# The first norm's reciprocal moved behind the projections, the bias load and the table store split, in a two-block forward pass

## The diff under test

- x is turned as loaded. The reciprocal root is applied later, to the projection's result: for blocks that hold features on partitions, as a row `RROW` of 256 values, the same on every partition, made by scaling the identity on VectorE and one product with ones; for blocks that hold tokens on partitions (values), as a scale for each partition.
- The squares and the root of x move from before the first product into slots 5 to 7. `scale_half(0, ...)` is gone.
- The second half of x is loaded behind the first two weight tiles, no longer ahead of them.
- `project_out` of the 8 feature blocks and of the mixed block goes from ScalarE to VectorE; the 3 value blocks stay on ScalarE.
- The bias's columns 0 to 127 repeat its columns 256 to 383 and are no longer loaded; the addition of the bias becomes two instructions except for the fox mixer.
- The table is stored in two steps: 8 of its 24 rows at first, the other 16 after the first bias has landed.
- The table's product moves from before the first product to slot 0.

```diff
@@ sync @@
-            for i in range(4):
-                z, half = i % 2, slice(D // 2 * (i // 2), D // 2 * (i // 2) + D // 2)
-                sp.dma_start(X[:, z, half], x_tok[:, z, half]).then_inc(S(f"x_loaded{i}"), 16)
+            def x_half(i):
+                for z in range(2):
+                    half = slice(D // 2 * i, D // 2 * i + D // 2)
+                    sp.dma_start(X[:, z, half], x_tok[:, z, half]).then_inc(S(f"x_loaded{2 * i + z}"), 16)
             sp.dma_start(IDN[:, :], a["ident"]).then_inc(S("ident_loaded"), 16)
+            x_half(0)
             for b in range(B_WOUT):
                 for j in range(4):
                     weight_tile(b, j, rows(a["w_in"], j * 4 * P, P * CH_AT[b], P * block_chunks(b)))
+                    if b == 0 and j == 1:
+                        x_half(1)
@@ gpsimd @@
-            pool.dma_start(tab_dram[:, :, 0:TABW], TAB[:, None, :].to_broadcast([24, SKEW, TABW])).then_inc(S("tab_stored"), 16)
+            pool.dma_start(tab_dram[0:8, :, 0:TABW], TAB[0:8, None, :].to_broadcast([8, SKEW, TABW])).then_inc(S("tab_stored"), 16)
...
             def load_bias(h0):
-                for off, col, n in ((255, 0, P), (127, P, T)):
-                    for p0 in range(0, P, SKEW):
-                        skew = bass.AP(tensor=tab_dram.tensor, offset=h0 * SKEW * (TABW + 1) + off - p0,
-                                       ap=[[TABW, SKEW], [SKEW * (TABW + 1), HEADS], [1, n]])
-                        pool.dma_start(BX[p0:p0 + SKEW, :, col:col + n], skew).then_inc(S("bias_loaded"), 16)
+                for p0 in range(0, P, SKEW):
+                    skew = bass.AP(tensor=tab_dram.tensor, offset=h0 * SKEW * (TABW + 1) + 127 - p0,
+                                   ap=[[TABW, SKEW], [SKEW * (TABW + 1), HEADS], [1, T]])
+                    pool.dma_start(BX[p0:p0 + SKEW, :, P:P + T], skew).then_inc(S("bias_loaded"), 16)
...
+            pool.wait_ge(S("bias_loaded"), 64)
+            pool.dma_start(tab_dram[8:24, :, 0:TABW], TAB[8:24, None, :].to_broadcast([16, SKEW, TABW])).then_inc(S("tab_stored"), 16)
             pool.wait_ge(S("cmp_z"), 2)
...
                 if u in (U_DIL - 1, U_MOBA - 1):
                     pool.wait_ge(S("logits_ready"), u + 1)
+                    pool.wait_ge(S("tab_stored"), 32)
                     load_bias(16 if u == U_DIL - 1 else 8)
@@ scalar @@
-            root_table()
-            for i in range(4):
-                act.wait_ge(S(f"x_loaded{i}"), 16)
-                tb, half = i % 2, slice(D // 2 * (i // 2), D // 2 * (i // 2) + D // 2)
-                squares(0, tb, i // 2, X[:, tb, half], Y[:, tb, half])
-            root(0)
             hi(0, None, 0)
...
+            def values_out(b):
                 act.wait_ge(S("unit_used"), count(b + 1, None, UPB))
+                act.wait_ge(S("rstd"), 1)
+                for z in range(2):
+                    ins = act.activation(PJ[:, CH_AT[b]:CH_AT[b] + 4, P * z:P * z + P],
+                                         G[b % 2][:, z, :].rearrange("p (j e) -> p j e", j=4), ACT.Copy, scale=RST[:, 0, z:z + 1])
                 ins.then_inc(gemm_read(b)[0], 1)
...
-                        project_out(b)
+                        if b in V_BLOCKS:
+                            values_out(b)
+                    if s in (5, 6):
+                        x0_squares(s - 5)
+                    if s == 7:
+                        root(0)
@@ vector @@
-            dve.wait_ge(S("tab_mm"), 1)
-            dve.tensor_tensor(TAB[:, :], PB[0][0:24, 0:TABW], TADD[:, :], ALU.add).then_inc(S("tab_ready"), 1)
-            dve.wait_ge(S("sq"), SQ0[0] + 4)
-            sum_parts(0, 2)
-            inverse_root(0)
-            for i in range(4):
-                scale_half(0, i)
-                if i == 1:
-                    lo(0, None, 0)
+            lo(0, None, 0)
...
+            def rstd_diagonals():
+                dve.wait_ge(S("sq"), SQ0[0] + 4)
+                sum_parts(0, 2)
+                inverse_root(0)
+                for tb in range(2):
+                    ins = dve.tensor_scalar(GROW[:, P * tb:P * tb + P], IDN[:, :], RST[:, 0, tb:tb + 1], None, ALU.mult)
+                ins.then_inc(S("rstd_diag"), 1)
+
+            def rstd_row():
+                dve.wait_ge(S("rstd_mm"), 1)
+                dve.tensor_copy(RROW[:, :], PB[3][:, 0:T]).then_inc(S("rstd_row"), 1)
+                dve.wait_ge(S("rstd_row"), 1)
+
+            def project_out(b):
+                n, first = block_chunks(b), CH_AT[b]
+                m = 2 if b == V_HALF else n
+                dve.wait_ge(S("unit_used"), count(b + 1, None, UPB))
+                if b == 3:
+                    dve.wait_ge(S("cmp_mm"), 2)
+                ins = dve.tensor_tensor(PJ[:, first:first + m, :], gview(b % 2, m), RROW[:, None, :].to_broadcast([P, m, T]), ALU.mult)
+                if b == V_HALF:
+                    for z in range(2):
+                        ins = dve.tensor_scalar(PJ[:, first + 2:first + 4, P * z:P * z + P],
+                                                G[b % 2][:, 1, T * z:T * z + T].rearrange("p (j e) -> p j e", j=2),
+                                                RST[:, 0, z:z + 1], None, ALU.mult)
+                ins.then_inc(gemm_read(b)[0], 1)
...
+                elif kind == "fox":
+                    dve.scalar_tensor_tensor(e, ps[:, :, 0:384], SCALE, add, ALU.mult, ALU.add).then_inc(S("logits_ready"), 1)
                 else:
-                    dve.scalar_tensor_tensor(e, ps[:, :, 0:384], SCALE, add, ALU.mult, ALU.add).then_inc(S("logits_ready"), 1)
+                    dve.scalar_tensor_tensor(e[:, :, 0:P], ps[:, :, 0:P], SCALE, add[:, :, T:3 * P], ALU.mult, ALU.add)
+                    dve.scalar_tensor_tensor(e[:, :, P:3 * P], ps[:, :, P:3 * P], SCALE, add[:, :, P:3 * P], ALU.mult, ALU.add)\
+                       .then_inc(S("logits_ready"), 1)
...
+                    if s == 0:
+                        tables()
+                    if s == 7:
+                        rstd_diagonals()
+                    if s == 8:
+                        rstd_row()
+                        project_out(0)
+                    if s % UPB == UPB - 1 and s > UPB and s // UPB not in V_BLOCKS:
+                        project_out(s // UPB)
@@ tensor @@
+            def turn_first(j):
+                bank(j % 3, "tok_lo", TURN0[0] + j + 1)
+                for tb in range(2):
+                    pe.wait_ge(S(f"x_loaded{2 * (j // 4) + tb}"), 16)
+                for cc in range(2):
+                    for tb in range(2):
+                        ins = pe.transpose(PB[j % 3][:, T * cc + P * tb:T * cc + P * tb + P],
+                                           X[:, tb, T * j + P * cc:T * j + P * cc + P], IDN[:, :])
+                ins.then_inc(S("turned"), 1)
+
             pe.wait_ge(S("ones_ready"), 1)
-            keep_busy(1, 11)
-            pe.wait_ge(S("tab_in_loaded"), 48)
-            pe.matmul(bank(0, "tab_ready", 1)[0:24, 0:TABW], REL[:, :], ONEHOT[:, :], start=True, stop=True).then_inc(S("tab_mm"), 1)
-            keep_busy(1, 7)
+            keep_busy(1, 13)
             pe.wait_ge(S("ident_loaded"), 16)
             for j in range(3):
-                turn_full(0, j, "tok_lo")
+                turn_first(j)
...
+            def rstd_row():
+                pe.wait_ge(S("rstd_diag"), 1)
+                pe.matmul(bank(3, "rstd_row", 1)[:, 0:T], ONE[:, 0:P], GROW[:, 0:T], start=True, stop=True).then_inc(S("rstd_mm"), 1)
...
                 half(1)
                 if s + 3 < 8:
-                    turn_full(0, s + 3, "tok_lo")
+                    turn_first(s + 3)
+                if s == 0:
+                    tables()
+                if s == 8:
+                    rstd_row()
```

More of the change, by code:

```diff
@@ L99 @@
 TURN0 = {0: 0, 2: 8, 3: 16, 5: 24, 6: 32}
-SCALED0 = {0: 0, 2: 4, 3: 8, 5: 16, 6: 24}
+SCALED0 = {2: 0, 3: 4, 5: 12, 6: 20}
 SQ0 = {0: 0, 2: 4, 3: 0, 4: 8, 5: 16, 6: 24, 7: 32}
@@ L227, in program @@
         OA = at("att_o", 67 * K, [P, 4, T])
+        RROW = at("rstd_row", 71 * K, [P, T])
         X2 = at("cmp_x2", A0 + 65 * K, [P, 2, T])
@@ L239, in program @@
         TADD = at("tab_add", A0 + 49 * K, [24, TABW])
-        TAB = at("tab", A0 + 51 * K, [24, TABW])
+        TAB = at("tab", 78 * K + 512, [24, TABW])
         REL = at("rel", A0 + 53 * K, [NBUCKETS, 24])
@@ L724, in _, with x0_squares @@
             hi(0, None, 3)
+            def x0_squares(half):
+                for tb in range(2):
+                    act.wait_ge(S(f"x_loaded{2 * half + tb}"), 16)
+                    cols = slice(D // 2 * half, D // 2 * half + D // 2)
+                    squares(0, tb, half, X[:, tb, cols], Y[:, tb, cols])
             def softmax(u):
@@ L1253, in _, with tables @@
             lo(0, None, 3)
+            def tables():
+                dve.wait_ge(S("tab_mm"), 1)
+                dve.tensor_tensor(TAB[:, :], PB[3][0:24, 0:TABW], TADD[:, :], ALU.add).then_inc(S("tab_ready"), 1)
```

(37 more changed lines are left out.)

## The computation

```python
def rmsnorm(x, g):
    xf = x.astype(jnp.float32)
    y = xf * lax.rsqrt(jnp.mean(xf * xf, axis=-1, keepdims=True) + EPS)
    return (y * g.astype(jnp.float32)).astype(x.dtype)
...
def hybrid_mixer(h, w_in, w_out, ...):
    # h @ w_in is cut into q, k, v of four mixers (5920 columns)
    # attention: softmax(q k^T * hd**-0.5 + bias_tab[t5_bucket(distance)]) v, causal, 256 keys at most
    # mixers a (compressed, selected, window), b (moba), d (dilated) use rel_bias; c (fox) has its own
...
def first_block(x, w_in, w_out, ...):
    h = rmsnorm(x, g_mix_pre[l])
    mix = hybrid_mixer(h, w_in[l], w_out[l], ...)
    x = x + rmsnorm(mix, g_mix_post[l])
    h2 = rmsnorm(x, g_mlp_pre[l])
    y = jnp.square(jax.nn.relu(h2 @ w_up[l])) @ w_down[l]
    x = x + rmsnorm(y, g_mlp_post[l])
```

## Baseline

| | |
|---|---|
| median of 3 runs | 2734.1 us (2732.14 to 2736.05) |
| profiled execution, its own time | 2733.16 us |
| its span in the trace | 2731.0 us |
| mean granted TensorE clock | 0.993 |
| TensorE (PE) busy | 2673.3 us, 98% |
| VectorE (DVE) busy | 1836.7 us, 67% |
| ScalarE (ACT) busy | 1318.5 us, 48% |
| GpSimd (POOL) busy | 283.6 us, 10% |

### Its profile

One profiled execution on the slowest core, in us unless ns is written; L12 is line 12 of the kernel. 1 busy time (PEld: TensorE's weight loads), 2 busy tenths in 40 slices (PEclk: granted clock), 3 DMA queues, 4 the chain that ended last, 5 costly groups with the idle time before them and its releaser, 6 DMA issues.

```text
span 2731.0 us, 42581 instructions
## 1 busy us (share of the span) xinstructions
PE 2673.3 (98%) x18128; PEld 2431.1 (89%) x18128; DVE 1836.7 (67%) x2145; ACT 1318.5 (48%) x1720; POOL 283.6 (10%) x265
## 2 busy tenths in 40 slices
PE   8899999999999999999999999998999999999998
PEld 8688886898998998988999999998899898898996
DVE  4555556599999777777667967667776545545455
ACT  4455454444443443466874336665454344444443
POOL 1132331000000000010100211110000000000010
PEclk9999999999999999999999999999999999999999
DMA  9445453477777787786567744455766555555553
GB/s 294 145 149 174 131 182 131 162 252 267 279 257 288 263 291 270 284 320 224 151 195 267 259 129 149 146 170 201 266 241 227 186 188 187 190 185 196 185 185 123
DMA packets 287037, 572.85 MB, mean 210 GB/s; under 512 B 9799, under 2 KB 28526, under 8 KB 286529
## 3 DMA queue, kind: packets, MB, share of 16 engines
q1 hardware_dynamic: 280736, 548.69, 58.9%
q0 software_dynamic: 6112, 21.45, 2.7%
HBM read 566.30 MB, written 3.27 MB: 209 GB/s over the span
## 4 chain that ended last, share of the span: by engine, by line
PE 86%; DVE 5%; ACT 4%; DMA 3%; issue 1%; POOL 1%; SPq 0%; DVEq 0%; ACTq 0%
PE p_gemm L1917 46%; PE p_gemm L1965 30%; PE p_gemm L1943 3%; DVE w_lo L1159 2%; DMA w_raw<-in_w_in 1%; ACT w_hi L669 1%; PE p_b L2090 1%; PE p_b L1985 1%; PE p_b L2121 1%; DVE ada_w L1193 1%; PE p_b L2028 1%; PE p_b L2281 1%; PE p_b L2290 1%; PE p_b L2345 1%; PE p_b L2179 1%
## 5 line engine op out<-in xcount | busy, mean ns | idle before, releaser
L1159 DVE TENSOR_TENSOR w_lo<-w_raw,w_hi 128x1024 fp32r<-128x1024 f32 (+1 forms) x864 | 1064.6, 1235 | 755.5 <-ACT w_hi L669 754.3
L669 ACT ACTIVATE w_hi<-w_raw 128x1024 fp32r<-128x1024 f32 (+1 forms) x864 | 897.0, 1040 | 1262.9 <-PE p_gemm L1917 712.1
L1917 PE MATMUL p_gemm<-h_hi,w_hi 128*128 128x256 f32 x2928 | 833.2, 285 | 7.4 <-DVE h_lo L1222 3.4
L1917 PE MATMUL p_gemm<-h_lo,w_hi 128*128 128x256 f32 x2928 | 824.3, 282 | 0.0
L1917 PE MATMUL p_gemm<-h_hi,w_lo 128*128 128x256 f32 x2928 | 824.3, 282 | 0.0
L1917 PEld LDWEIGHTS p_gemm<-h_hi,w_hi 128*128 128x128 f32 x2928 | 553.6, 189 | 15.5 <-issue 6.0
L1917 PEld LDWEIGHTS p_gemm<-h_lo,w_hi 128*128 128x128 f32 x2928 | 554.0, 189 | 0.4
L1917 PEld LDWEIGHTS p_gemm<-h_hi,w_lo 128*128 128x128 f32 x2928 | 553.6, 189 | 0.0
L1965 PE MATMUL p_gemm<-w_hi,a_hi 128*128 128x512 f32 x1024 | 400.6, 391 | 0.0
L1965 PE MATMUL p_gemm<-w_hi,a_lo 128*128 128x512 f32 x1024 | 398.8, 389 | 0.0
L1965 PE MATMUL p_gemm<-w_lo,a_hi 128*128 128x512 f32 x1024 | 398.5, 389 | 0.0
(11 more groups left out here) (352 smaller groups left out, 2526.8 us busy)
## 6 DMA issues: line engine op xcount, KB each, us to landing
w_raw<-in_w_mlp SPq DMA_DIRECT2D x128, 1024.0 KB, 5.1
w_raw<-in_w_in SPq DMA_DIRECT2D x108, 1024.0 KB, 5.3
ada_w<-in_w_ada SPq DMA_DIRECT2D x96, 1024.0 KB, 5.3
w_raw<-in_w_up SPq DMA_DIRECT2D x64, 1024.0 KB, 7.9
w_raw<-in_w_down SPq DMA_DIRECT2D x64, 1024.0 KB, 8.6
w_raw<-in_w_out SPq DMA_DIRECT2D x32, 1024.0 KB, 5.3
w_raw<-in_w_in SPq DMA_DIRECT2D x36, 768.0 KB, 4.6
cmp_w<-in_phi_w POOLq DMA_DIRECT2D x2, 2048.0 KB, 21.1
```

Source lines behind the costliest of these rows:

```text
L669: act.activation(WH[:, s % 4, :, 0:n], RAW[:, s // 2, 2 * (s % 2):2 * (s % 2) + 2, 0:n], ACT.Copy)\
L1159: dve.tensor_tensor(WL[:, s % 4, :, 0:n], RAW[:, s // 2, 2 * (s % 2):2 * (s % 2) + 2, 0:n], WH[:, s % 4, :, 0:n].bitcast(F32), ALU.subtrac ...
L1917: ins = pe.matmul(dst, w[:, s % 4, kk, cols], x[:, k, :], start=k == 0 and m % 2 == 0 and i == 0, stop=k == KC - 1 and i == 2, skip_group_ ...
```

## Timing with the edit

Run time stayed within half a per cent, down by 0.19%.

The changed kernel takes 2729.31 us (median of 22 runs, 2725.66 to 2731.79) against 2735.11 us of the kernel before, measured beside it (22 runs, 2730.90 to 2737.16). The ratio is 0.9981, 95% interval [0.9975, 0.9987]: 5.2 us or 0.19% faster. The profiled execution took 2727.94 us, with a span of 2726.1 us and a mean granted clock of 0.994.

A forecast was written before the change was run, and what follows sets the result against it. TensorE was taken as busy nearly throughout, waiting in the first 75 us on the first product's chain, then on full DMA engines. Removing 1.3 MB was to give 5 to 5.5 us, taken in full: 2728.6 us, range 2723.5 to 2733 us.

The forecast's parts named there:

- 5 to 5.5 us from 1.3 MB less DMA traffic ahead of one weight tile: Up to 75 us: 1.3 MB less is 4.1 us at 320 GB/s; short packets removed, so 5 to 5.5 us taken.
- an early first product only lengthens the later wait for weights: First 75 us: starting the product 4.7 us earlier alone only lengthens the later weight wait, as the DMA engines are full.
- a little may come back: From 54 to 75 us, clock at 0.92: a little of the lowered clock may return; no size given.
- tile at 11.2 us, product at 13.6 us: Kernel start: 1 MB of x behind the first tile saves some 2.7 us; product starts 4.7 us earlier than 18.36 us.
- The wait for the reciprocal row: Slot 8: TensorE waits 1 to 2 us on the reciprocal row, taken off its 4.7 us head start.
- After 75 us the gain passes through to the end: After 75 us: TensorE is the limit, so the gain should pass through to the end.
- VectorE has room: Nine blocks: VectorE has room for about 1.2 us more each, plus an extra instruction for each bias addition.
- the attention chain near 118 us: Near 118 us: VectorE's work or the second store delays it, costing over 5.5 us; kernel 2737 us; chance of slower 0.06.

## Afterwards

### Why the prediction was right in the total, and where its steps missed

**The main cause is the bytes.** The forecast was 5 to 5.5 us from 1.3 MB less DMA traffic ahead of one weight tile, and 5.2 us were measured in all. Before, the chain had a DMA link of 28.31 us that ended with a weight tile at 68.62 us, and slot 16 (the first unit of the projection's block 2) started at 71.11 us. In the changed kernel it starts at 67.00 us. The two halves of the change were also run apart. With the smaller bias load and the two-step store alone, slot 16 starts at 66.84 us, and the kernel is 3.3 us faster, with 0.8 to 5.7 us as the interval (ratio 0.9988 [0.9979, 0.9997]). With the reordered norm alone it starts at 71.30 us, and the kernel is no faster (1.0005 [0.9996, 1.0013]). So removing the bytes is worth 3.3 us with the old norm and 6.6 us with the new one, and reordering the norm is worth -1.4 us with the full bytes and 1.9 us with the smaller ones, neither of them clear of the noise. That part of the forecast, that an early first product only lengthens the later wait for weights, held.

What is less sure is where the time is gained. The profiled executions of the changed kernel and of the one before are 4.9 us apart, but only 1.9 us of lead are left at 400 us, and 2.6 us arise between 1195 and 1354 us, in blocks that the change doesn't touch. The kernel with the smaller DMA traffic alone has no lead left at 400 us. Against the kernel with the reordered norm alone, which gains nearly as much as the changed one in those blocks (2.3 us), the bytes show up where they should: 4.3 us at slot 16 and 5.1 us at the first product of the output projection (381.40 against 386.49 us).

**The bytes moved the wait by less than forecast, and the clock made up for it.** Slot 16 starts 4.1 us earlier, which is 1.3 MB at 320 GB/s and no more; the forecast took 5 to 5.5 us. At slot 19 the lead was 5.7 us, as the three slots from 16 on took 8.40 us instead of 10.02 us: without the wait before them the granted clock did not fall (1.00 from 72 to 78 us instead of 0.78). Of this the forecast said only that a little may come back.

**The first product starts 3.2 us earlier, not 4.7.** Forecast: tile at 11.2 us, product at 13.6 us. Measured: the tile is there at 11.94 us, and the split of the tile and that of x alternate on ScalarE and VectorE (1.06, 1.55, 1.23 and 1.66 us), so the product starts at 15.18 us. Of the 1.6 us that the forecast was off, 0.74 us are the tile and 0.84 us the split of x, which the sum left out.

**Most of that head start was gone one slot later.** At slot 1 only 0.9 us of the 3.2 were left. The clock took 1.3 us; the forecast had it give a little. TensorE had stood idle for 4.3 us before this first product (the wait on `h_lo`), and the granted clock of 10 to 20 us was 0.83: the low level, 1.2 GHz, for part of it. The 24 products of slot 0 took 4.43 us instead of 3.11 us. With 8 filler products put into the idle time the clock was 1.00, they took 3.10 us, and slot 1 started 1.56 us earlier (0.24 us of which the kernel had at its first product). The other 0.9 us go to the table's product, which the change puts behind slot 0 (0.75 us in the chain), a term that the forecast did not have.

**The wait for the reciprocal row was right.** Forecast 1 to 2 us; slot 8 takes 46.93 - 42.46 = 4.47 us, a plain slot 2.84 us, so 1.6 us (1.1 us of wait, and the product itself). After it the changed kernel was 0.7 us behind the one before, and still came out ahead at slot 16.

**"After 75 us the gain passes through to the end" failed.** At slot 19 the lead was 5.7 us; at slot 20 it was 2.6 us. TensorE waits 2.26 us there for the compression's input, where it had waited 0.80 us before, and the 32 products behind the wait take 8.75 us at a clock of 0.85, where they had taken 7.07 us. The wait belongs to a chain that begins where block 1 ends: its move out of PSUM, the copy of the keys by DMA, the window sums on VectorE. Before, the 2.9 us wait for weights in front of slot 16 and the low clock behind it ran at the same time and hid most of it. The chain has no fixed length, and weights still set it: from the end of block 1 to the compression product it took 11.1 to 12.1 us where the tiles ahead of the move in its queue had landed by then, as in the changed kernel, and 14.6 to 16.7 us where one landed later: in the kernel before (15.2 us), with the smaller DMA traffic alone (15.1 us; tile near 70.28 us, move at 72.19 us) and with the fillers (14.6 us; 66.61 and 69.98 us). Moving this product one slot later removed the wait and the low clock, and the kernel took 2723.65 us (ratio 0.9961 [0.9948, 0.9973]), twice the gain of the change (3.6 us more by the two profiled executions). It is this new limit, and not the attention chain near 118 us that the forecast named for the other side, that took the time: the wait there is 3.4 us in both traces, and the 48 products behind it even take 1.2 us less.

**"VectorE has room" missed a queue.** Its busy time rose only from 1836.7 to 1846.3 us. But the move of block 1 now stands behind the rest of the weight pieces. The changed kernel and the one with the smaller DMA traffic, the norm as before and the compression weights loaded earlier both start slot 16 at 67.00 us. In the latter ScalarE moves the block at 68.29 us and the key copies are issued at 69.59 us; in the changed kernel VectorE first finishes a rest and moves the block at 69.49 us, and the copies are issued at 71.00 us. That is 1.4 us later for the copies, of which 0.8 us are left at the compression product (79.22 against 78.38 us). The timeline of the changed kernel (start, us, engine, line, operation), VectorE and then GpSimd:

```profile
68.35 1.23 DVE L1164 TENSOR_TENSOR w_lo<-w_raw,w_hi 128x1024 fp32r<-128x1024 f32 x1 [1.31 <-ACT w_hi L679]
69.49 1.22 DVE L1279 TENSOR_TENSOR proj<-p_gemm,rstd_row 128x1024 f32<-128x1024 f32 x1
...
71.00 0.55 POOL L522 DMA_DIRECT2D cmp_x<-proj  x1 [15.37 <-DVE proj L1279]
```

and of the kernel with the norm as before, ScalarE and then GpSimd:

```profile
68.29 1.01 ACT L770 ACTIVATE proj<-p_gemm 128x1024 f32<-128x1024 f32 x1
...
69.59 0.55 POOL L515 DMA_DIRECT2D cmp_x<-proj  x1 [21.60 <-ACT proj L770]
```

The Trainium skill (PSUM — Partial Sum Buffer, Engine vs sequencer instructions) says that the queues of ScalarE, VectorE and GpSimd are strict FIFO, that is, worked off in order. These rows agree: VectorE stands idle for 1.31 us before the rest at 68.35 us, though block 1 is finished near 67 us, and moves it only behind that rest.

The same move costs more at the end of the projection. There it stands between the last weight piece and the split of the projection's input (`proj` L1279 and L1282, 0.60 + 0.78 us), and the wait for the first output projection product is 3.6 us in the kernel before and in the two with ScalarE's move, and 5.0 us in the five others. With 5.49 us instead of 4.60 us for the 12 products behind it, the lead of the changed kernel falls from 4.2 us to 1.9 us. This loss too was missing from the forecast.

**The size of the gain was right by luck.** The direction and the main term held, but the number came out of misses that offset each other: the move of slot 16 and the head start were over-sized, the clock behind the old wait gave back more than a little, the losses at the compression product and at the end of the projection were not in the sum, and 2.6 us between the two profiles lie in blocks that the sum doesn't cover.

Of the 5.2 us, 3.3 us come with the bytes alone. The other 1.9 us are a rough figure, as the intervals of the two overlap, and what part of the norm's change brings them was not isolated. A gain of that size and more needs no part of the norm: the kernel with the norm as before, the smaller DMA traffic and the first compression weights loaded earlier was 8.2 us faster (ratio 0.9970 [0.9960, 0.9981]). Why the order of these loads matters so much is only partly known. The tile ahead of block 1's move came 3.9 us sooner there (66.38 against 70.28 us), and the key copies with it. While the skewed bias is read the DMA engines move 190 to 275 GB/s at a share near or above 1.0, and 364 GB/s at the same share once it has landed; what sets how long those reads take was not isolated.

### What to carry to other kernels

When a kernel waits for bytes, count the bytes up to the tile that ends the wait, and take what is not needed out of that stretch: here 1.3 MB moved a slot by 4.3 us, and 3.6 us of head start alone did not move it. Then look for the chains that the old wait had hidden, and shift their consumer by a slot: that was worth about as much again (5.5 us by the ratios, 3.6 us between two profiled executions). When a move out of PSUM changes its engine, look at what stands ahead of it in the new queue, and not only at the engine's busy time. A head start that leaves TensorE idle just before is partly paid in low clock.

### What the runs showed of the hardware that was not expected

- A full DMA share is not a full throughput. From 40 to 52 us of the changed kernel, while the bias is read back in skewed rows, the 16 engines have a share of 1.04 and move 200 GB/s; from 10 to 20 us they have 1.05 and move 397 GB/s. The Trainium skill (Trainium Kernel Development and Optimization, Key Constraints) says that transfers issued from different engines' queues run on the same 16 DMA engines and interleave. The traces agree that they share the engines: in this stretch SyncE's queue has 0.588 of them and GpSimd's 0.448. A packet of SyncE's queue, which carries the block weights, took 159 ns on average here (16 x 12 us x 0.588 / 711 packets) and 95 ns from 10 to 20 us (16 x 10 us x 1.045 / 1755). Not every load of GpSimd does this: in the kernel with the compression weights loaded earlier, from 28 to 34 us, a packet of SyncE's queue took 85 ns (16 x 6 us x 0.648 / 732) beside that load, and both queues together moved 363 GB/s. Why the skewed reads do it, the runs do not show.

```profile
40.00:52.00 12.00, 10.88 (x91) 10.62 (x90) 3.81 (x7) 7.47 (x12) 0.00 (x0) 1.00 1.04 200
```

- TensorE arriving 1.56 us earlier did not make the kernel faster but, as far as the runs tell, slower than the change alone: 2731.89 against 2729.31 us as medians, 3.3 us by the two ratios, whose intervals just overlap. The wait in front of the compression product was 4.75 us instead of 2.26 us, since the product's input came 0.9 us later. The loads were issued in other places (the second compression load at 49.41 us instead of 54.48 us), but that this is the cause was not tested.

- A wait costs more than its own length when the clock falls behind it. In the three traces where TensorE waited 2.26, 4.75 and 4.95 us for the compression's input, the 32 products behind the wait took 8.54 to 8.75 us; in the five where it waited 0 to 1.83 us they took 7.02 to 7.07 us.
